# Sums of squares behind the next tile, and two or four blocks per operation in the sweeps of a two-layer decoder step

## The chip, the cores and the metric

The kernel runs on the 8 cores of one Trainium2 chip. Each of the four prompts is shared by two cores: the even core has its first 1024 tokens and 64 sample tokens (8 sequences of 8), the odd core has the other 1024 with 130 tokens in front of them for the convolution and the window. Nothing is exchanged between cores. The metric is device time in microseconds of the slowest core.

## The reference

One step of a trunk of two layers, model width 2048, FFN width 5632. Only what the change touches, in order, for a layer:

```python
h   = rmsnorm(x, norm_mix[i])               # over 2048 features
mix = concat([tok_mixer(h), cross_attention(h)])
x   = x + mix @ w_out                       # 2048 x 2048
h   = rmsnorm(x, norm_ffn[i])
x   = x + (silu(h @ w_gate) * (h @ w_up)) @ w_down
# rmsnorm(x, g) = x * rsqrt(mean(x*x) + 1e-6) * g
```

After layer 0, x is normed for layer 1 ("n1" below); after layer 1 it is normed with norm_final ("fin") and stored.

## The kernel before

Everything is kept transposed: features lie on the 128 partitions in 16 blocks c (or d), tokens lie along the free axis. The residual `xT` is fp32, 16 blocks by 1088 tokens on an even core (1154 on an odd one). Tokens are worked in three tiles ti of 364, 364 and 360 columns on an even core (386, 384, 384 or 342, 342, 340 on an odd one). `make_plan` writes one list of steps by hand; each engine's program walks the same list and issues what is its own, with waits on semaphores. So the order of steps is the order of every engine's queue, and an engine that waits at one step holds all its later ones.

A sweep (line 378) is the last part of a product that adds into `xT`. There are four: p2 of layer 0 and 1 (6 of the 16 input blocks of the output projection, so 6 matmuls a block) and dn of layer 0 and 1 (the last 4 input blocks of the down projection, 4 matmuls a block). For each tile and output block d it does this: PE makes the product in a PSUM bank of the pool "G" (six banks); DVE adds the bank to `xT[:, d]` (line 1560); ACT squares the new `xT[:, d]` into a bf16 buffer, one of six (step "sq", line 1272); PE multiplies the square by a matrix of ones, which sums over the partitions into the bank of ("stat", nid) (step "one", line 1038). The sums stay three squares behind, and are all made up for at block 15 (line 190). Then comes `root` (line 200): ACT takes Ln and then Exp of -0.5 times it, which gives 1/rms for each token. The tile's 16 applications (step "app", line 1511) go on the list `pending`; one is run after each block of the next tile, two from block 8 on (`run`, line 210). An application is one DVE operation: block times gain (one value per partition, `gvec`) times root.

The sets normed are ("ffn", l, ti) in p2, ("n1", ti) in dn of layer 0 and ("fin", ti) in dn of layer 1. ("fin", ti) is applied in place on `xT`, and after each four blocks SP stores them (step "yout"). What is left pending of the last tile is run right after the sweep: before the first products of the FFN, before the keys of layer 1, or as the kernel's last work.

In ffn (line 435) the first two blocks of gate and up are made tile by tile as steps "g" (ACT: silu into `sg`) and "u" (DVE: product); after them come the steps "hx", sums of halves of the normed input on DVE, and a Strassen-like scheme of the remaining blocks, which ends in dn. The tensors sbe_rx, sbe_ra, sbe_rb, sbe_rc, sbe_rn and sbe_rs in the rows are the regions of an even core: rx is `xT`, ra and rb hold inputs and results in bf16, rc scratch, rn roots and two buffers of squares, rs weights. Helpers record the operations of several steps under one line: L915 is every plain group of matmuls, L1047 the sums of squares, L1412 every `tensor_tensor`, L1415 every `scalar_tensor_tensor`, L1221 every ACT operation.

Of the kernel before, what the change touches and what calls it, by code (L numbers as in the profile page):

```python
# [5 lines left out]
F32 = mybir.dt.float32  # L6
# [3 lines left out]
ALU = mybir.AluOpType  # L10
# [3 lines left out]
NF = 44  # L14
# [17 lines left out]
class Core:  # L32
# [22 lines left out]
    "pool_p", "pool_conv", "pool_qs",  # L55
# [3 lines left out]
class Marks:  # L59
# [8 lines left out]
    def done(self, ins, sem, key, by=1):  # L68
        self.n[sem] = self.n.get(sem, 0) + by
        assert self.at.get(key, (sem, self.n[sem])) == (sem, self.n[sem]), key  # L70
        self.at[key] = (sem, self.n[sem])
        ins.then_inc(self.sems[sem], by)

# [26 lines left out]
class Plan:  # L100
# [89 lines left out]
    def square(self, nid, c):  # L190
        m = self.norms[nid]
        if c == 0:
            self.take(("stat", nid), "N")
        self.entry("sq" + m["bufs"], m["nbufs"], (nid, c))
        self.step("sq", nid, c)
        m["got"].append(c)
        while len(m["got"]) > (m["nbufs"] // 2 if c < 15 else 0):
            self.step("one", nid, m["got"].pop(0))

# [4 lines left out]

    def apply(self, nid, c):
        self.step("app", nid, c)
        if nid[0] == "fin" and c % 4 == 3:
            self.step("yout", nid[1], c)
# [6 lines left out]
def make_plan(core):  # L215
# [162 lines left out]
    def sweep(kind, nid, TL, nk, weights, after=None):  # L378
        for ti in range(3):
            for d in range(16):  # L380
                p.dense(kind + (ti, d), nk, *weights)
                if nid:
                    p.square(nid + (ti,), d)
                    p.run(2 if d >= 8 else 1)
            if nid:
                p.run(len(p.pending))
                p.root(nid + (ti,))
                p.pending += [(nid + (ti,), c) for c in range(16)]
            if after and ti == 0:
                after()  # L390
# [44 lines left out]
    def ffn(l, TL, pool, nid):  # L435
# [35 lines left out]
        for ti in range(3):  # L471
            for j in range(2):
                p.dense(("g", l, j, ti), 16, ("wg", l, j))
                p.entry("sg", 2, (l, j, ti))
                p.dense(("u", l, j, ti), 16, ("wu", l, j))
                if ti:
                    p.step("hx", l, (6, 1, 7, 3)[2 * ti + j - 2])
            if ti:
                for name in (("E2", "D6"), ("E1", "E5", "D7"))[ti - 1]:
                    sums(gm[0][0], name)  # L480
# [62 lines left out]
    p.run(len(p.pending))  # L543
# [3 lines left out]
    p.run(len(p.pending))  # L547
    p.pools["G"] = [0, 1, 2]
    p.step("caches")
    for ti in range(3):  # L550
        for gp in range(2):
            p.dense(("k", ti, gp), 16, ("awin", gp))
    p.step("kout")
# [60 lines left out]
    p.run(len(p.pending))  # L614
    p.pools["G"] = [0, 1, 2, 3, 4, 5]
    ffn(1, T1, "f1", ("fin",))
    p.run(len(p.pending))
# [60 lines left out]
def build():  # L678
# [66 lines left out]
    def program(core):  # L745
# [29 lines left out]
        rr = [view("RN", 4 * TW + 4 * TW * i, (TW,), F32) for i in range(2)]  # L775
        rmem = view("RN", 12 * TW, (256,), F32)
# [25 lines left out]
        sg = [view("RC", 1600 * i, (400,), F32) for i in range(2)]  # L802
# [75 lines left out]
        def root_of(nid):  # L878
            return rmem if nid[0] == "m0" else rr[p.ring["rr", nid][0]]

# [338 lines left out]
        def scalar(e, q):  # L1219
            def copy(out, in_, func=AF.Copy, **kw):  # L1220
                return e.activation(out=out, in_=in_, func=func, **kw)  # L1221
# [48 lines left out]
            for s in p.steps:  # L1270
# [15 lines left out]
                elif kind == "root":  # L1286
# [8 lines left out]
                    done(copy(out, out, AF.Exp, scale=-0.5), "act_root", s)  # L1295
                elif kind == "qm" and s[1] and s[2] % 2:
# [42 lines left out]
                elif kind == "g":  # L1339
                    _, l, f, ti = s  # L1340
                    a, b = (TB, T1)[l][ti]
                    i_, old = p.ring["sg", s[1:]]
                    if old is not None:
                        q.wait_ge(("out", ("u",) + old))
# [65 lines left out]
        def vector(e, q):  # L1410
# [94 lines left out]
            for s in p.steps:  # L1505
# [54 lines left out]
                elif kind in ("p1", "p2", "dn"):  # L1560
# [536 lines left out]
```

## Time and profile before

| | us |
|---|---|
| median of 3 timed runs | 2787.1 |
| lowest and highest of them | 2685.96, 2945.15 |
| the profiled execution | 2682.57 |
| its span on core 2, the slowest | 2681.0 |
| spans of the even cores | 2678.6 to 2681.0 |
| spans of the odd cores | 2654.9 to 2656.8 |
| PE busy, core 2 | 2603.3 (97%) |
| DVE busy | 1785.4 (67%) |
| ACT busy | 516.0 (19%) |
| POOL busy | 678.3 (25%) |

The span goes from the first to the last instruction of a core. Busy times are those of core 2. The mean granted clock of TensorE was 0.993 of full speed on the even cores and 0.994 on the odd ones.

### The profile page before, as it was taken

How to read it: one execution, taken by the hardware profiler on the slowest of the kernel's cores; microseconds unless marked ns; L12 is line 12 of the kernel's file. 1: busy time of each engine (PE TensorE's matmuls, PEld its weight loads, DVE VectorE, ACT ScalarE, POOL GpSimd, SP SyncE). 2: the span in 40 equal slices, each digit the busy share in tenths (PEclk: the TensorE clock that was granted, in tenths of full speed). 3: DMA queues.
4: the chain of work that ended last, by engine and by line, in shares of the span. 5: the costliest groups of instructions: out<-in, count | busy, mean ns of one | idle time of the engine just before them, and what ended most of it. 6: DMA issues, size and time to landing. Idle time of an engine off the chain costs nothing.

```text
span 2681.0 us, 56012 instructions; the slowest of 8 cores (2654.9 to 2681.0 us)
## 1 busy us (share of the span) xinstructions
PE 2603.3 (97%) x20834; PEld 1969.6 (73%) x20836; DVE 1785.4 (67%) x3055; ACT 516.0 (19%) x1362; POOL 678.3 (25%) x962
## 2 busy tenths in 40 slices
PE   5999999999999999999989989999999999999996
PEld 2666666688888888888856655568888888888883
DVE  2434434778777786877773467577777778677777
ACT  3223201210110101011043455331011010101104
POOL 0013211004032130403203666300403214040320
PEclk9999999999999999999999999999999999999998
DMA  8675547144445454444544642604454544445444
GB/s 196 119 127 95 89 57 133 33 79 77 83 77 88 74 95 80 79 80 80 91 107 81 113 68 38 124 17 83 77 95 72 88 80 81 86 75 92 72 64 134
DMA packets 80189, 232.86 MB, mean 87 GB/s; under 512 B 11488, under 2 KB 24352, under 8 KB 79904
## 3 DMA queue, kind: packets, MB, share of 16 engines
q0 software_dynamic: 61648, 204.79, 45.0%
q1 hardware_dynamic: 18272, 24.41, 3.0%
q8 instruction: 178, 2.92, 0.4%
q14 instruction: 91, 0.75, 0.1%
HBM read 424.80 MB, written 11.11 MB: 163 GB/s over the span
## 4 chain that ended last, share of the span: by engine, by line
PE 92%; DVE 4%; DMA 2%; issue 1%; ACT 0%; SPq 0%; DVEq 0%; POOL 0%; ACTq 0%; POOLq 0%
PE bank L1141 40%; PE bank L915 28%; PE bank L1193 19%; PE bank L1047 1%; PE bank L1058 1%; DMA sbe_rx<-xe 1%; DVE sbe_rx L1412 1%; DVE sbe_rx L1415 1%; DVE sbe_rb L1415 0%; PE bank L980 0%; DMA sbe_rs<-conv_w_in 0%; PE bank L935 0%; DVE sbe_rc L1412 0%; DVE bank L1429 0%; PE bank L1008 0%
## 5 line engine op out<-in xcount | busy, mean ns | idle before, releaser
L1412 DVE TENSOR_TENSOR sbe_rx<-sbe_rx,bank 128x544 f32<-128x544 f32 (+2 forms) x848 | 547.3, 654 | 199.3 <-PE bank L915 121.6
L1412 DVE TENSOR_TENSOR sbe_rc<-sbe_rc,bank 128x544 f32<-128x544 f32 (+3 forms) x552 | 382.8, 696 | 427.6 <-PE bank L1141 307.3
L1221 ACT ACTIVATE sbe_rc<-bank 128x544 f32<-128x544 f32 (+7 forms) x248 | 139.9, 566 | 1599.3 <-PE bank L1141 1044.2
L915 PE MATMUL bank<-sbe_ra,sbe_rs 128*128 128x364 bf16 (+2 forms) x2512 | 401.6, 317 | 1.2 <-ACT sbe_ra L1221 0.6
L915 PEld LDWEIGHTS bank<-sbe_ra,sbe_rs 128*128 128x128 bf16 x2512 | 242.0, 98 | 139.4 <-issue 9.2
L915 PE MATMUL bank<-sbe_rb,sbe_rs 128*128 128x364 bf16 (+1 forms) x1680 | 272.4, 318 | 0.2 <-issue 0.2
L1141 PE MATMUL bank<-sbe_ra,sbe_rc 128*128 128x272 bf16 x2016 | 254.1, 279 | 0.0
L1141 PE MATMUL bank<-sbe_rb,sbe_rc 128*128 128x272 bf16 x2016 | 254.1, 279 | 0.0
L915 PEld LDWEIGHTS bank<-sbe_rb,sbe_rs 128*128 128x128 bf16 x1680 | 161.3, 98 | 94.2 <-issue 4.7
L1141 PE MATMUL bank<-sbe_ra,sbe_rs 128*128 128x272 bf16 x1792 | 225.9, 279 | 0.5 <-DVE sbe_rc L1412 0.5
L1141 PE MATMUL bank<-sbe_rb,sbe_rs 128*128 128x272 bf16 x1776 | 223.8, 279 | 0.5 <-DVE sbe_rc L1412 0.5
L1141 PEld LDWEIGHTS bank<-sbe_rb,sbe_rc 128*128 128x128 bf16 x2016 | 197.3, 98 | 36.3
L1141 PEld LDWEIGHTS bank<-sbe_ra,sbe_rc 128*128 128x128 bf16 x2016 | 197.3, 98 | 36.3
L1853 POOL TENSOR_SCALAR sbe_rc<-sbe_rc,sb_st 128x128 bf16<-128x128 bf16 (+2 forms) x256 | 168.5, 672 | 169.2 <-DVE sb_st L1464 72.0
L1141 PEld LDWEIGHTS bank<-sbe_ra,sbe_rs 128*128 128x128 bf16 x1792 | 175.3, 98 | 32.9 <-issue 0.7
L1141 PEld LDWEIGHTS bank<-sbe_rb,sbe_rs 128*128 128x128 bf16 x1776 | 173.7, 98 | 32.7 <-issue 0.7
L1193 PE MATMUL bank<-sbe_rc 128*128 128x272 bf16 x1280 | 164.6, 279 | 0.9
L1412 DVE TENSOR_TENSOR sbe_rc<-sbe_rs 128x1024 bf16<-128x1024 bf16 x216 | 147.6, 684 | 0.0
L1193 PEld LDWEIGHTS bank<-sbe_rc 128*128 128x128 bf16 x1280 | 124.5, 98 | 26.3 <-issue 3.6
L1770 POOL DMA_DIRECT2D sbe_rs<-w_gate x80 | 43.4, 543 | 385.5 <-PE bank L1141 219.6
L1412 DVE TENSOR_TENSOR sbe_rs<-sbe_rs 128x1024 bf16<-128x1024 bf16 (+1 forms) x202 | 127.4, 657 | 0.0
L1802 POOL TENSOR_TENSOR sbe_rc<-sbe_rs 128x512 bf16<-128x512 bf16 x70 | 80.5, 1150 | 165.5 <-PE bank L1193 119.6
(195 smaller groups left out, 3292.8 us busy)
## 6 DMA issues: line engine op xcount, KB each, us to landing
sbe_rs<-w_gate POOLq DMA_DIRECT2D x80, 512.0 KB, 5.9
sbe_rs<-w_up POOLq DMA_DIRECT2D x77, 512.0 KB, 6.1
sbe_rs<-w_down_pairs POOLq DMA_DIRECT2D x70, 512.0 KB, 6.3
sbe_rs<-conv_w_in POOLq DMA_DIRECT2D x37, 512.0 KB, 9.6
sbe_rs<-w_out_a POOLq DMA_DIRECT2D x32, 320.0 KB, 4.3
sbe_rs<-attn_w_in POOLq DMA_DIRECT2D x20, 512.0 KB, 7.0
sbe_rx<-xe SPq DMA_DIRECT2D x8, 728.0 KB, 12.9
y<-sbe_rx SPq DMA_DIRECT2D x8, 728.0 KB, 4.0
```

Of the source, the lines that this page charges most:

```text
L915: i = e.matmul(out, lhsT=lhs(k), rhs=rhs(k), start=k == 0, stop=k == n - 1)
L1047: i = e.matmul(bk(("stat", nid))[:, :b - a], lhsT=onesb[:], rhs=buf[:, :b - a], start=c == 0, stop=c == 15)
L1058: i = e.matmul(bk(("qm", ti, j))[:, 0:b - a], lhsT=W(("cin", 36 + j), (16, 128))[:, k, :], rhs=bigA[:, k, a:b], start=k == 0, stop=k == 15)
L1141: i = e.matmul(banks[b0 + j][:, 0:n], lhsT=wt[:, k, :], rhs=(X7[l][k // 4][:, k % 4, n * j:n * j + n] if i_ == 7 else x[:, k, n * j:n * j ...
L1193: i = e.matmul(banks[b0 + j][:, 0:n], lhsT=wt(k), rhs=x(k, n * j, n * j + n), start=opens and k == 0, stop=k == 3, skip_group_check=not opens)
L1221: return e.activation(out=out, in_=in_, func=func, **kw)
L1412: return e.tensor_tensor(out=out, in0=a, in1=b, op=op)
L1415: return e.scalar_tensor_tensor(out=out, in0=a, scalar=s_, in1=b, op0=op0, op1=op1)
L1770: done(e.dma_start(out=out, in_=src), "w_" + sl, ("w", k), 16)
L1802: done(e.tensor_tensor(out=s1, in0=blocks[:, 2, :], in1=blocks[:, 3, :], op=ALU.add), "pool_ds", s + ("S1",))
L1853: i = e.tensor_scalar(out=v, in0=v, scalar1=s_[:, 16 + hd:17 + hd], scalar2=None, op0=ALU.mult)
```

## The change

In all four sweeps, block 15 no longer makes up for the last sums of squares: three stay open. The new `close` makes them, takes the root and lists the applications. It is called behind the second block of the next tile (d == 1), for the last tile behind the first "g" product of the FFN, behind the first key product ("k", 0, 0), or at the kernel's end. In the FFN the 16 pending applications are then run 8 at a time behind the two "u" products of tile 0.

In dn alone, DVE adds two output blocks in one operation over a pair of banks (behind the odd block), and the two squares follow it. Also in dn alone, for blocks 0 to 11 of tiles 0 and 1, and for blocks 8 to 15 of ("fin", 2), an application is split: ACT multiplies the block by its gain (step "xg", fp32, into `XG` of eight blocks for n1, in place for fin), and behind the fourth one DVE multiplies four blocks by the root (step "app4", the root repeated over the four). The buffer `sg` moves to another offset, with a wait in layer 1 for stores long issued.

```diff
+    def same(self, key, other):
+        self.at[key] = self.at[other]
...
-    def square(self, nid, c):
+    def square(self, nid, c, keep=0):
...
-        while len(m["got"]) > (m["nbufs"] // 2 if c < 15 else 0):
+        while len(m["got"]) > (m["nbufs"] // 2 if c < 15 else keep):
             self.step("one", nid, m["got"].pop(0))
+
+    def close(self, nid):
+        for c in self.norms[nid]["got"]:
+            self.step("one", nid, c)
+        self.root(nid)
+        self.pending += [(nid, c) for c in range(16)]
...
+    def four(self, nid, c):
+
+        if nid == ("fin", 2):
+            return c >= 8
+        return nid[0] in ("n1", "fin") and nid[1] < 2 and c < 12
+
     def apply(self, nid, c):
-        self.step("app", nid, c)
+        if self.four(nid, c):
+            if nid[0] == "n1":
+                self.entry("xg", 8, (nid, c))
+            self.step("xg", nid, c)
+            if c % 4 == 3:
+                self.step("app4", nid, c - 3)
+        else:
+            self.step("app", nid, c)
...
     def sweep(kind, nid, TL, nk, weights, after=None):
+        if kind[0] == "dn":
+            p.turn["G"] = 0
         for ti in range(3):
             for d in range(16):
                 p.dense(kind + (ti, d), nk, *weights)
-                if nid:
-                    p.square(nid + (ti,), d)
-                    p.run(2 if d >= 8 else 1)
-            if nid:
-                p.run(len(p.pending))
-                p.root(nid + (ti,))
-                p.pending += [(nid + (ti,), c) for c in range(16)]
+                if ti and d == 1:
+                    p.close(nid + (ti - 1,))
+                if kind[0] == "p2":
+                    p.square(nid + (ti,), d, 3)
+                elif d % 2:
+                    p.square(nid + (ti,), d - 1)
+                    p.square(nid + (ti,), d, 3)
+                p.run(2 if d >= 8 else 1)
+            p.run(len(p.pending))
...
                 p.dense(("g", l, j, ti), 16, ("wg", l, j))
+                if ti == 0 and j == 0:
+                    p.close(("ffn", l, 2))
                 p.entry("sg", 2, (l, j, ti))
                 p.dense(("u", l, j, ti), 16, ("wu", l, j))
+                if ti == 0:
+                    p.run(8)
...
             p.dense(("k", ti, gp), 16, ("awin", gp))
+            if (ti, gp) == (0, 0):
+                p.close(("n1", 2))
+                p.run(len(p.pending))
...
     ffn(1, T1, "f1", ("fin",))
+    p.close(("fin", 2))
     p.run(len(p.pending))
...
+                elif kind == "xg":
+                    nid, c = s[1:]
+                    a, b = p.norms[nid]["tile"]
+                    q.wait_ge(("gvec",))
+                    if nid[0] == "n1":
+                        old = p.ring["xg", (nid, c)][1]
+                        if old is not None:
+                            q.wait_ge(("app",) + old)
+                        q.wait_ge(("mm", ("sp", "wu", 0, NF - 2, ORDER[-1])))
+                    else:
+                        q.wait_ge(("one", nid, c))
+                    done(copy(scaled(nid, c, 1), xT[:, c:c + 1, a:b], scale=gvec[:, p.norms[nid]["gi"], c:c + 1]), "act_xg", s)
...
+                elif kind == "app4":
+                    nid, c = s[1:]
+                    a, b = p.norms[nid]["tile"]
+                    q.wait_ge(("root", nid))
+                    q.wait_ge(("xg", nid, c + 3))
+                    root = rows[p.ring["rr", nid][0]][:, :, 0:b - a].to_broadcast([128, 4, b - a])
+                    done(tt(dst_of(nid)[:, c:c + 4, a:b], scaled(nid, c, 4), root, ALU.mult), "dve_h", ("app", nid, c + 3))
+                    for k in range(c, c + 3):
+                        m.same(("app", nid, k), ("app", nid, c + 3))
+                elif kind == "dn":
+                    _, l, gi, ti, d = s
+                    a, b = (TB, T1)[l][ti]
+                    if d % 2:
+                        first = ("dn", l, gi, ti, d - 1)
+                        two = pairs[p.bank[first] // 2][:, :].rearrange("p (a b) -> p a b", a=2)[:, :, 0:b - a]
+                        q.wait_ge(("mm", s))
+                        done(tt(xT[:, d - 1:d + 1, a:b], xT[:, d - 1:d + 1, a:b], two, ALU.add), "dve_out", ("out", s))
+                        m.same(("out", first), ("out", s))
```

## Rows read from the trace of the kernel before

**Rows 1.** The page's head and busy times.
```profile
span 2681.0 us, 56012 instructions; the slowest of 8 cores (2654.9 to 2681.0 us)
...
PE 2603.3 (97%) x20834; PEld 1969.6 (73%) x20836; DVE 1785.4 (67%) x3055; ACT 516.0 (19%) x1362; POOL 678.3 (25%) x962
```

**Rows 2.** PE in order of time, dn sweep of layer 0: start, us, operation.
```profile
1337.27 2.63 PE L915 MATMUL bank<-sbe_ra,sbe_rs 128*128 128x364 bf16 x16 [0.58 <-DVE sbe_ra L1412]
...
1347.74 0.78 PE L915 MATMUL bank<-sbe_ra,sbe_rs 128*128 128x364 bf16 x4
...
1348.51 0.78 PE L915 MATMUL bank<-sbe_ra,sbe_rs 128*128 128x364 bf16 x4
...
1350.88 2.63 PE L915 MATMUL bank<-sbe_ra,sbe_rs 128*128 128x364 bf16 x16
...
1369.42 2.60 PE L915 MATMUL bank<-sbe_ra,sbe_rs 128*128 128x360 bf16 x16
...
1386.80 14.91 PE L915 MATMUL bank<-sbe_rb,sbe_rs 128*128 128x364 bf16 x96
```

**Rows 3.** Stretches: length, busy PE, PEld, DVE, ACT, POOL; clock; DMA; GB/s.
```profile
1349.30:1368.00 18.70, 14.41 (x81) 7.09 (x79) 15.47 (x33) 9.95 (x19) 0.00 (x0) 1.00 0.22 66
2630.00:2648.80 18.80, 15.10 (x81) 0.99 0.50 147
2648.80:2651.00 2.20, 2.20 (x9) 0.50 0.62 110
```

**Rows 4.** DVE in order of time, dn sweep of layer 0.
```profile
1349.40 0.53 DVE L1412 TENSOR_TENSOR sbe_rx<-sbe_rx,bank 128x364 f32<-128x364 f32 x1 [0.24 <-PE bank L915]
...
1375.60 0.59 DVE L1415 SCALAR_TENSOR_TENSOR sbe_rb<-sbe_rx,sb_gvec,sbe_rn 128x364 bf16<-128x364 f32 x1
1376.11 0.52 DVE L1412 TENSOR_TENSOR sbe_rx<-sbe_rx,bank 128x360 f32<-128x360 f32 x1
1376.55 0.59 DVE L1415 SCALAR_TENSOR_TENSOR sbe_rb<-sbe_rx,sb_gvec,sbe_rn 128x364 bf16<-128x364 f32 x1
```

**Rows 5.** PE in order of time, end of p2 and start of FFN, layer 0.
```profile
498.85 1.14 PE L1047 MATMUL bank<-sbe_rc,sb_onesb 128*128 128x360 bf16 x3
...
500.79 2.63 PE L915 MATMUL bank<-sbe_rb,sbe_rk 128*128 128x364 bf16 x16
...
520.52 2.60 PE L915 MATMUL bank<-sbe_rb,sbe_rk 128*128 128x360 bf16 x16
```

**Rows 6.** ACT in order of time, dn sweep of layer 0.
```profile
1350.08 0.51 ACT L1221 ACTIVATE sbe_rc<-sbe_rx 128x364 bf16<-128x364 f32 x1 [0.27 <-DVE sbe_rx L1412]
1351.13 1.28 ACT L1221 ACT_TABLE_LOAD   x1 [0.54 <-PE bank L1047]
1352.42 0.47 ACT L1221 ACTIVATE sbe_rn<-bank 128x364 f32<-128x364 f32 x1
1352.99 0.51 ACT L1221 ACTIVATE sbe_rn<-sbe_rn 128x364 f32<-128x364 f32 x1
...
1384.50 1.82 ACT L1221 ACTIVATE sbe_rc<-sbe_rx 128x360 bf16<-128x360 f32 x4 [0.96 <-DVE sbe_rx L1412]
```

**Rows 7.** Groups by shape, whole span: count, busy us, mean ns, idle before.
```profile
L1412 DVE TENSOR_TENSOR sbe_rx<-sbe_rx,bank 128x544 f32<-128x544 f32 x560 | 397.2, 719 | 76.9 <-PE bank L1193 76.9
L1412 DVE TENSOR_TENSOR sbe_rx<-sbe_rx,bank 128x364 f32<-128x364 f32 x192 | 100.6, 530 | 90.2 <-PE bank L915 89.6 <-issue 0.3
L1412 DVE TENSOR_TENSOR sbe_ra<-sbe_rb 128x4352 bf16<-128x4352 bf16 x2 | 4.8, 2421 | 0.0
L1221 ACT ACTIVATE sbe_rc<-sbe_rc,sb_convw 128x364 f32<-128x364 f32 x24 | 14.4, 598 | 47.8 <-DVE sbe_rc L1412 47.8
```

**Rows 8.** PE, then DVE, in order of time, dn sweep of layer 1.
```profile
2629.99 2.63 PE L915 MATMUL bank<-sbe_rb,sbe_rs 128*128 128x364 bf16 x16
...
2648.82 4.04 PE L915 MATMUL bank<-sbe_rb,sbe_rs 128*128 128x360 bf16 x16
...
2668.56 8.15 DVE L1415 SCALAR_TENSOR_TENSOR sbe_rx<-sbe_rx,sb_gvec,sbe_rn 128x360 f32<-128x360 f32 x16 [2.37 <-ACT sbe_rn L1221]
```

More of the change, by code:

```diff
@@ L54 @@
     "dve_out", "dve_h", "dve_stat", "dve_conv", "dve_hm", "dve_const", "dve_pt", "dve_merge", "dve_p",
-    "pool_p", "pool_conv", "pool_qs",
+    "pool_p", "pool_conv", "pool_qs", "act_xg",
 ]
@@ L542, in make_plan @@
     sweep(("p2", 0), ("ffn", 0), TB, 6, ws)
-    p.run(len(p.pending))
     ffn(0, TB, "f0", ("n1",))
     p.use("c", [("awin", k) for k in range(4)])
-    p.run(len(p.pending))
     p.pools["G"] = [0, 1, 2]
@@ L613, in make_plan @@
     sweep(("p2", 1), ("ffn", 1), T1, 6, ws, att_over)
-    p.run(len(p.pending))
     p.pools["G"] = [0, 1, 2, 3, 4, 5]
     ffn(1, T1, "f1", ("fin",))
+    p.close(("fin", 2))
     p.run(len(p.pending))
@@ L775, in program @@
         rr = [view("RN", 4 * TW + 4 * TW * i, (TW,), F32) for i in range(2)]
+        rows = [view("RN", 4 * TW + 4 * TW * i, (1, TW), F32) for i in range(2)]
+        XG = [view("RC", 19200 + 6400 * i, (4, 400), F32) for i in range(2)]
         rmem = view("RN", 12 * TW, (256,), F32)
@@ L801, in program @@
         DS = [[view("RC", EO + 3072 * i + 1024 * j, (4, 128)) for j in range(3)] for i in range(2)]
-        sg = [view("RC", 1600 * i, (400,), F32) for i in range(2)]
+        sg = [view("RC", TO + 1600 * i, (400,), F32) for i in range(2)]
         KT = view("RC", 0, (2, core.keys))
@@ L879, in root_of, with scaled @@
             return rmem if nid[0] == "m0" else rr[p.ring["rr", nid][0]]
+        def scaled(nid, c, n):
+            a, b = p.norms[nid]["tile"]
+            if nid[0] == "fin":
+                return xT[:, c:c + n, a:b]
+            i_ = p.ring["xg", (nid, c)][0]
+            return XG[i_ // 4][:, i_ % 4:i_ % 4 + n, 0:b - a]
         def feat(nid, c):
@@ L1342, in scalar @@
                     i_, old = p.ring["sg", s[1:]]
+                    if l:
+                        stored(q, 1)
                     if old is not None:
@@ L1559, in vector @@
                     done(i, "dve_out", ("out", s))
-                elif kind in ("p1", "p2", "dn"):
+                elif kind == "app4":
+                    nid, c = s[1:]
+                    a, b = p.norms[nid]["tile"]
+                    q.wait_ge(("root", nid))
[13 more added lines that the diff above has]
+                        m.same(("out", first), ("out", s))
+                elif kind in ("p1", "p2"):
                     l = s[1]
```

## The prediction, made blind

> **What bounds it now.** I read the page first, then the waits by stage, then the order of instructions on each engine around the sweeps. The page gives a span of 2681.0 us and a busy PE for 2603.3 of them [rows 1], so whatever is to be won is PE's 78 idle us, and whatever makes PE wait elsewhere is lost in full. The profiled execution took 2682.57 us, 1.6 above its span; I sum against it. The three timed runs go from 2685.96 to 2945.15 with a median of 2787.1; the profiled one agrees with the lowest to 0.13%, so my number is for an execution like that. The even cores end last (the slowest at 2681.0, the fastest odd one at 2654.9 [rows 1]), so I follow core 2.
>
> The change touches four sweeps: second half of the output projection (p2) and of the down projection (dn), in each layer. In a dn tile each block is 4 matmuls and one matmul that sums squares, 0.155 us apart (16 in 2.63 with the last one's 0.31): blocks start 0.77 us apart (1347.74 to 1348.51), 12.4 us for 16 [rows 2]. The first tile runs at that pace. The next two take 18.5 (1350.88 to 1369.42) and 17.4 us (to 1386.80) [rows 2], and in the stretch from 1349.3 to 1368 DVE is busy for 15.5 of 18.7 us and ACT for 10.0 [rows 3]. The DVE rows say why [rows 4]: one addition and one application of the norm start 0.95 us apart (0.44 and 0.51), two applications make it 1.46. Sixteen of both are 15.2 us, and PE follows. So DVE bounds these tiles. In p2 a block is 1.08 us of PE and DVE keeps up; PE stands only at the tile's edge, for the last squares [rows 5].
>
> **The tile's edges.** The last sums now stand behind two blocks of the next tile. Before, the four sums at a p2 edge took from 498.85 to 500.79 [rows 5] where four starts of 0.155 us are 0.62: 1.32 us lost. The five other edges lose 1.13, 1.13, 1.14, 1.13 and 1.31 by the same reading. Sum -7.2 us for both layers. Does the root, now later, stop anything? In p2 the applications start about 2 us later, but 16 x 0.95 = 15.2 us of DVE fits a tile of 17.4, banks are six, and PE needs nothing of it before the next stage. At the seam with the FFN the order on ACT becomes silu, root, silu: two more table loads of 1.28 us [rows 6]. The silu of the first block is ready at about 2.7 us from the seam, so load, silu, load and root end at about 7, and 16 applications in two lots with two products between them end at about 16; PE asks for that tile after 19.8 (500.79 to 520.52 [rows 5]). Nothing, and if that cover were gone, at most the 2.6 us of two loads a layer.
>
> **Durations of the new operations.** An addition of 364 columns takes 530 ns and one of 544 takes 719 [rows 7], 1.05 ns a column: two blocks (728) take 0.91, and 0.82 start to start. Eight save 8 x 0.06 = 0.5 us a tile only. The multiplication of four blocks by the root (1456 fp32 columns) isn't in the trace. By that slope it takes 1.67 us, 1.58 start to start, against 4 x 0.51 = 2.04. Its bounds: 0.81 at the rate of the bf16 row (2421 ns for 4352 columns [rows 7]), and 2.36, four times 590. I take 1.58, as the fp32 rows on the same two tiles are the nearest. The new scaling on ACT has a row of its own kind, a copy with a scale per partition, fp32 to fp32, 364 columns: 598 ns [rows 7], where Exp without one takes 0.51 us [rows 6]. Squares run 0.44 apart (four in 1.82 us [rows 6]); I take 0.53 for the scaling, with 0.44 and 0.60 as bounds.
> The Trainium skill (ScalarE: Activation LUTs, What ACT_TABLE_LOAD costs) puts about 93 ns on each per-partition pointer operand and lets neighbours overlap by the same; the two rows differ by 0.09 us, which agrees. By its figures the scaling would run at 0.49 and the sum below would be 2 us less.
>
> **The dn tiles, in order of time.** Throughput alone looks good: DVE 8 x 0.82 + 3 x 1.58 + 4 x 0.51 = 13.3 us, ACT 16 x 0.44 + 12 x 0.53 + 1.1 for the root = 14.5, PE 12.4. But the orders are fixed. On ACT: root, squares 0 and 1, scalings 0 and 1, squares 2 and 3, scalings 2 and 3, squares 4 and 5, and so on. On DVE: addition (0,1), addition (2,3), multiplication 0-3, addition (4,5), addition (6,7), multiplication 4-7, addition (8,9), multiplication 8-11, application 12, addition (10,11), applications 13 to 15, additions (12,13) and (14,15). The multiplication waits for scaling 3, which ACT gives after eight operations; addition (4,5) is queued behind it on DVE; square 4 on ACT waits for that addition; and scaling 7 is behind square 4. The two engines take turns instead of working side by side. Queued behind it all is PE, which wants square 4 before it goes on to block 8.
> Handovers by rows: from DVE's end to a square 0.15 (1349.93 to 1350.08); from a square's end to PE 0.14 (1350.59 to the sum one slot ahead of 1350.88); from PE to ACT 0.09 (that sum's end to 1351.13), and I take the same from ACT to DVE; from the end of a block's starts on PE to DVE 0.27 (1348.51 + 0.62 to 1349.40) [rows 2, 4, 6]. With T the start of the tile's first block on PE, in the second tile:
> the two blocks end at 1.24, the three sums at 1.87; table load, Ln and Exp take 2.37 [rows 6], to 4.33, and the next operation starts 0.1 ahead of that; the eight ACT operations end at 4.23 + 4 x 0.44 + 4 x 0.53 + 0.06 = 8.17.
> One turn is 0.09 + 1.58 + 0.91 + 0.15 + 3.94 = 6.67: scaling 7 ends at 14.84.
> The next turn has five operations behind the addition (one scaling is done while ACT waits): 2.73 + 2.53, scaling 11 at 20.10.
> Then multiplication, application, addition, three applications, addition, handover: 0.09 + 1.58 + 0.51 + 0.82 + 1.53 + 0.91 + 0.15 = 5.59 to square 12, 0.65 to its sum, 0.16 for it: 26.5, where the next tile starts. PE at full clock is ready earlier at each of these points.
> The third tile has no table load (root 1.08 [rows 6]): 1.3 less, 25.2. Together 51.7 against 35.9 before (1350.88 to 1386.80): +15.8 in layer 0. After it the keys start at once, as they did; the third tile's applications end some 12.6 us after that, and PE's last matmul that needs one comes at about 12.6 too: nothing. The first tile pays 0.1 us a pair for the longer addition and gains its edge: 13.5 against 13.6.
> In layer 1 the end counts: before, 2629.99 to 2676.71 is 46.7 us [rows 8]. Now 51.7, then last squares, sums and root to 2.8, eight applications 4.1 and two multiplications 3.3: 61.9, so +15.2. The scalings hide behind the eight applications. The last store is as large as before and keeps its price.
>
> **PE's clock.** Before, the clock was granted at 1.00 and 0.99 in these tiles, but after the tile from 2630 to 2648.8, in which PE was busy 15.1 of 18.8 us, it stood at 0.50 (1.2 instead of 2.4 GHz) [rows 3], and 16 matmuls took 4.04 us against 2.63 [rows 8, 2]. The new tiles hold PE's 12.4 us of work in some 26, so I expect more of that. At half clock the first two blocks and sums cost 1.4 to 1.7 us more a tile and blocks 14 and 15 about 1.2: at most 5.3 a sweep, at least 0. I take the middle, 2.5 a sweep, as only part of the stretch should be slow: +5.0.
>
> **Sum.** 2682.57 - 7.2 + 15.8 + 15.2 + 5.0 = 2711.4, so 2711 us, 1.1% slower. Bounds: clock -5 to +6; scaling, 11 on the path in each of 4 tiles, -4 to +3; multiplication, 3 in each of 4 tiles, -9 to +9 (0.77 less or 0.78 more each). Not all at one end: 2692 to 2730.
>
> **Rivals.** *Throughput decides* (0.12): DVE and ACT overlap and the busiest sets the tile. Then two tiles take 14.5 each and one table load, 30.3, then 1.2 to where PE goes on: -4.4 a sweep, with -0.7 at the end and -7.2: 2682.57 - 16.7 = 2666. For it: DVE at 83% in these tiles [rows 3]. Against it: it needs an order that the queues don't have.
> The Trainium skill (Perfetto Trace Analysis, Optimizing Scalar/DVE Operations) has both rules: group operations where the engine is saturated, break them up where it isn't but makes bubbles on others. The first gives this rival's time, the second my forecast's sign; the stretch at 83% is near enough to saturation that the page alone doesn't decide.
> *Turns are shorter* (0.07): a turn is real, but ACT gets its squares early enough to save a third of it; each of the four tiles loses 5 to 8 us less than I reckon, 2679 to 2691. Against it: no second addition is ahead of a multiplication.
> *Past 2%* (0.05): the four-block operation with a repeated root runs at half rate, 3.1 us and not 1.58. Twelve on the path: +18, more idle PE and full half clock +6: 2735 and up. It decides from 3.2 us each. Against it: fp32 rows of DVE keep 1.02 to 1.05 ns a column whatever the shape.
> *The change doesn't do what it says*: the last sums still stop PE, because square 15 isn't ready after two blocks. In p2 they come 1.9 us later where 1.3 were missing; it can't cost over 1 us.
>
> **Chances and range.** My case 0.76; rivals as given. The range of 80% takes my case's bounds and part of the shorter turns: 2684 to 2733. A difference under 2% (54 us) is about what a measurement here can't tell from none: faster by over 2% 0.01, within 0.93, slower 0.06.
>
> **What would show it.** In the profile after: additions of 2 x 364 columns at 0.91 us and multiplications of 1456 at 1.67; on DVE in the second dn tile a wait for ACT of 3 to 4 us ahead of each of the first two multiplications, and on ACT a wait for DVE of some 2.7 ahead of squares 4 and 8; second and third dn tile 25 to 29 us on PE; no wait at p2's edges; clock of 0.5 in places. I am wrong if those tiles take under 18 us, if the multiplication isn't 1.5 to 1.8, or if the FFN's start stalls.

## The result and the profile after

| | before | after |
|---|---|---|
| the profiled execution, us | 2682.57 | 2712.81 |
| its span (core 2 in both) | 2681.0 | 2711.3 |
| median of the timed runs, one chip | 2736.53 | 2711.73 |
| lowest | 2682.43 | 2710.26 |
| ratio after / before, 95% interval | | 1.0101 [1.0071, 1.0130] |

The change makes the kernel 1.0% slower, about 27 us, and the interval ends well away from no change. The two medians seem to say the opposite, because two of the four timed runs before (2787.1 and 2945.15 us) and one of the four after (2821.31) ran slower for a reason outside the kernels; the ratio compares the others.

The page's head and busy times, which answer to [rows 1]: DVE works 10.3 us less, ACT 26.1 us more, and PE is busy 8.7 us longer with the same matmuls, since more of them ran at half clock.

```profile
span 2711.3 us, 55846 instructions; the slowest of 8 cores (2686.1 to 2711.3 us)
...
PE 2612.0 (96%) x20834; PEld 1973.1 (73%) x20836; DVE 1775.1 (65%) x2965; ACT 542.1 (20%) x1422; POOL 676.2 (25%) x962
```

**PE in the dn sweep of layer 0** (start, us, operation; answers to [rows 2]). The first products of each tile and the first key product give the tile times: 13.65 (1333.13 to 1346.78), 26.35 (to 1373.13) and 25.59 us (to 1398.72), where they were 13.61, 18.54 and 17.38. In the second tile the first two blocks (1346.78) and the three late sums come first; the row at 1348.72 is the third and fourth block. PE waits for a square (releaser ACT) up to 3.9 us at a time.

```profile
1333.13 2.63 PE L956 MATMUL bank<-sbe_ra,sbe_rs 128*128 128x364 bf16 x16 [0.58 <-DVE sbe_ra L1467]
1336.40 0.32 PE L1088 MATMUL bank<-sbe_rn,sb_onesb 128*128 128x364 bf16 x1 [0.64 <-ACT sbe_rn L1262]
...
1346.78 1.40 PE L956 MATMUL bank<-sbe_ra,sbe_rs 128*128 128x364 bf16 x8
...
1348.72 1.39 PE L956 MATMUL bank<-sbe_ra,sbe_rs 128*128 128x364 bf16 x8
...
1358.21 0.32 PE L1088 MATMUL bank<-sbe_rc,sb_onesb 128*128 128x364 bf16 x1 [2.87 <-ACT sbe_rc L1262]
...
1373.13 1.86 PE L956 MATMUL bank<-sbe_ra,sbe_rs 128*128 128x360 bf16 x8
...
1395.47 0.46 PE L1088 MATMUL bank<-sbe_rn,sb_onesb 128*128 128x360 bf16 x1 [3.92 <-ACT sbe_rn L1262]
...
1398.72 3.95 PE L956 MATMUL bank<-sbe_rb,sbe_rs 128*128 128x364 bf16 x16
```

**Stretches of the dn sweep and the keys' start** (columns as in [rows 3]). The first cut lies at the third block of tile two, behind the late sums: the first stretch is tile one and 1.94 us more, the second is tile two without them. In the second stretch DVE is busy 12.85 of 24.41 us and ACT 14.11: neither is the bound by throughput, where DVE was busy 15.47 of 18.70 before [rows 3]. The clock column falls to 0.83 and, at the first keys, to 0.69.

```profile
1333.13:1348.72 15.59, 14.53 (x89) 8.28 (x89) 8.94 (x11) 7.22 (x16) 0.49 (x1) 1.00 1.05 294
1348.72:1373.13 24.41, 14.15 (x70) 7.30 (x70) 12.85 (x15) 14.11 (x29) 0.00 (x0) 0.88 0.00 1
1373.13:1398.72 25.59, 16.72 (x81) 8.92 (x80) 13.85 (x16) 13.69 (x30) 0.00 (x0) 0.83 0.00 1
1398.72:1403.00 4.28, 4.28 (x21) 2.36 (x20) 0.62 (x1) 1.13 (x3) 2.44 (x5) 0.69 0.65 118
```

**DVE, then ACT, in order of time, second tile** (answers to [rows 4, 6]). Read the two together. DVE stands 3.83 us until ACT has scaled block 3, then multiplies (1.67) and adds two pairs (1.73). Only the first of these additions, ended at about 1357.5, releases ACT, which had stood 2.69 us; it then works through eight operations while DVE stands 3.03 us. One turn, from multiplication to multiplication, is 1361.31 - 1354.97 = 6.34 us for four blocks, where the two engines' work in it is 3.3 and 3.7 us: they nearly add up, since only the second addition overlaps with ACT's work.

```profile
1350.22 0.91 DVE L1467 TENSOR_TENSOR sbe_rx<-sbe_rx,bank 128x728 f32<-128x728 f32 x1 [1.02 <-PE bank L956]
1354.97 1.67 DVE L1467 TENSOR_TENSOR sbe_rb<-sbe_rc,sbe_rn 128x1456 bf16<-128x1456 f32 x1 [3.83 <-ACT sbe_rc L1262]
1356.56 1.73 DVE L1467 TENSOR_TENSOR sbe_rx<-sbe_rx,bank 128x728 f32<-128x728 f32 x2
1361.31 1.67 DVE L1467 TENSOR_TENSOR sbe_rb<-sbe_rc,sbe_rn 128x1456 bf16<-128x1456 f32 x1 [3.03 <-ACT sbe_rc L1262]
```
```profile
1357.56 0.90 ACT L1262 ACTIVATE sbe_rc<-sbe_rx 128x364 bf16<-128x364 f32 x2 [2.69 <-DVE sbe_rx L1467]
1358.37 1.07 ACT L1262 ACTIVATE sbe_rc<-sbe_rx,sb_gvec 128x364 f32<-128x364 f32 x2
1359.35 0.89 ACT L1262 ACTIVATE sbe_rc<-sbe_rx 128x364 bf16<-128x364 f32 x2
1360.14 1.56 ACT L1262 ACTIVATE sbe_rc<-sbe_rx,sb_gvec 128x364 f32<-128x364 f32 x3
...
1363.96 0.90 ACT L1262 ACTIVATE sbe_rn<-sbe_rx 128x364 bf16<-128x364 f32 x2 [2.26 <-DVE sbe_rx L1467]
```

**PE at the end of p2** (answers to [rows 5]). One sum still waits 0.23 us for its square; the FFN's first product starts 0.37 us after it, and the three sums left open run behind that product in 0.62 us with no wait.

```profile
495.81 0.31 PE L1088 MATMUL bank<-sbe_rc,sb_onesb 128*128 128x360 bf16 x1 [0.23 <-ACT sbe_rc L1262]
496.18 2.63 PE L956 MATMUL bank<-sbe_rb,sbe_rk 128*128 128x364 bf16 x16
498.64 0.62 PE L1088 MATMUL bank<-sbe_rc,sb_onesb 128*128 128x360 bf16 x3
```

**DVE at the kernel's end** (answers to [rows 8]): eight applications, then two multiplications of 1440 columns.

```profile
2698.81 4.12 DVE L1470 SCALAR_TENSOR_TENSOR sbe_rx<-sbe_rx,sb_gvec,sbe_rn 128x360 f32<-128x360 f32 x8 [2.77 <-ACT sbe_rn L1262]
2702.85 3.22 DVE L1467 TENSOR_TENSOR sbe_rx<-sbe_rx,sbe_rn 128x1440 f32<-128x1440 f32 x2
```

**Where the 30.3 us of the span went, core 2.** Up to the step behind the first FFN products of layer 0 the kernel gains 4.2 (530.28 to 526.12). Of this 1.2 is there before the p2 sweep starts (445.57 and 444.36), where the even cores of the kernel before lie 2.9 us apart, so it can't be put down to the change; 2.9 is p2 with the seam behind it (84.71 to 81.76 us). The dn sweep of layer 0 loses 16.1 (49.53 to 65.59). From the keys to the second dn sweep it loses 1.9 (1386.80 to 2615.93 is 1229.13 us, now 1398.72 to 2629.78, 1231.06), in which p2 of layer 1 with its seam gains 2.7 (84.73 to 82.03). These two gains are the same within 0.1 us on all four even cores. The dn sweep of layer 1, with its last applications, loses 15.5 (2615.93 to 2676.71 is 60.78 us; 2629.78 to 2706.07 is 76.29), and what follows the last operation of DVE loses 0.9. Sum: -4.2 + 16.1 + 1.9 + 15.5 + 0.9 = +30.2, up to rounding.

### The profile page after: what moved, and what is told of

Read it like the earlier page. It is cut to its first block, busy times and chain, and to the rows that moved or that the text cites. A ratio compares the mean times of both kernels' runs of the same rounds, so it can differ in the third digit from the quotient of the medians.

```text
span 2711.3 us, 55846 instructions; the slowest of 8 cores (2686.1 to 2711.3 us)
## 1 busy us (share of the span) xinstructions
PE 2612.0 (96%) x20834; PEld 1973.1 (73%) x20836; DVE 1775.1 (65%) x2965; ACT 542.1 (20%) x1422; POOL 676.2 (25%) x962
## 3 DMA queue, kind: packets, MB, share of 16 engines
q1 hardware_dynamic: 18272, 24.41, 3.0%
## 4 chain that ended last, share of the span: by engine, by line
PE 92%; DVE 3%; issue 2%; DMA 1%; ACT 1%; SPq 0%; DVEq 0%; POOL 0%; ACTq 0%; POOLq 0%
PE bank L1182 40%; PE bank L956 28%; PE bank L1234 19%; PE bank L1088 1%; DMA sbe_rx<-xe 1%; PE bank L1099 1%; DVE sbe_rx L1467 1%; ACT sbe_rc L1262 1%; PE bank L1021 0%; PE bank L976 0%; DVE sbe_rc L1467 0%; DVE sbe_ra L1470 0%; ACT sbe_rn L1262 0%; DVE sbe_rb L1470 0%; DVE bank L1484 0%
## 5 line engine op out<-in xcount | busy, mean ns | idle before, releaser
L1467 DVE TENSOR_TENSOR sbe_rx<-sbe_rx,bank 128x544 f32<-128x544 f32 (+4 forms) x800 | 541.5, 685 | 201.4 <-PE bank L956 124.2
L1234 PEld LDWEIGHTS bank<-sbe_rc 128*128 128x128 bf16 x1280 | 124.4, 98 | 26.5 <-issue 3.6
```

The lines of the kernel that those rows point to most:

```text
L1234: i = e.matmul(banks[b0 + j][:, 0:n], lhsT=wt(k), rhs=x(k, n * j, n * j + n), start=opens and k == 0, stop=k == 3, skip_group_check=not opens)
L1467: return e.tensor_tensor(out=out, in0=a, in1=b, op=op)
```

## The experiments

The theory to test: the two dn sweeps lose because ACT and DVE take turns. The multiplication of four blocks stands in DVE's queue ahead of the next additions and waits for scalings that stand in ACT's queue behind squares, which need those additions. The rivals: the pairs alone do it; the four-block size does it; any split costs more than it saves; PE's clock does it. All edits are against the changed kernel. "dn tiles" below are the three tiles of the dn sweep of layer 0, on the slowest core of each profiled execution, each from its first product to that of the next. The stretches shown are cut as above, at the third block of tile two (in e6_twice at its first). The expectations call these stretches tiles: the 15.6 and 24.4 us of the changed kernel that they name are 13.65 and 26.35 by tile. The sum over a sweep is the same either way.

**e1_edges**: late sums at all edges, but no pairs and no split.

```diff
     def four(self, nid, c):
-        if nid == ("fin", 2):
-            return c >= 8
-        return nid[0] in ("n1", "fin") and nid[1] < 2 and c < 12
+        return False
...
-                if kind[0] == "p2":
+                if True:
                     p.square(nid + (ti,), d, 3)
...
-                elif kind == "dn":
+                elif kind == "dn" and False:
...
-                elif kind in ("p1", "p2"):
+                elif kind in ("p1", "p2", "dn"):
```

> The change without its dn part: the last sums stand behind the next tile's second block in all four sweeps, but dn adds, squares and applies block by block, as before the change. Theory (turns between DVE and ACT cost the time): no turns are left, DVE bounds the second and third dn tile again with its 15.2 us of work and a root that comes some 2 us later, so these tiles take 17 to 19 us each and the edges of p2 give 7 us; ratio to before 0.994 to 0.998 (2667 to 2677 us). Rival (the later root is what stops the dn tiles): second and third dn tile at 21 us and more, ratio 1.000 or above.

Measured: ratio to before 0.9973 [0.9961, 0.9984], median 2676.71 us. The stretches (columns as in [rows 3]):

```profile
1334.50:1348.21 13.71, 13.71 (x88) 8.53 (x89) 10.21 (x20) 8.11 (x17) 0.49 (x1) 1.00 1.15 327
1348.21:1364.64 16.43, 12.57 (x72) 6.21 (x70) 13.90 (x30) 8.64 (x16) 0.00 (x0) 1.00 0.02 8
1364.64:1381.60 16.96, 14.29 (x82) 7.25 (x81) 15.62 (x33) 8.88 (x19) 0.55 (x2) 1.00 0.00 1
```

The tiles take 12.02 (the second starts at 1346.52), 18.12 and 16.96 us, together 47.10 us against 49.53 before and 65.59 after: the late sums are worth 2.4 us in this sweep, and the whole loss lies in the pairs and the split. DVE is busy 13.90 of 16.43 us in the second stretch, so this kernel is bound as the one before was. It is faster than both kernels, by 0.3% against the one before.

**e3_pairs**: pairs, no split (`four` returns False, nothing else).

> The change without the split of the applications: additions of two blocks and two squares behind them stay, each block is applied in one DVE operation with gain and root. Theory (turns): DVE waits for ACT only at the root, so second and third dn tile take 16 to 19 us; the first stays at 15.6 as in the changed kernel; ratio 0.993 to 0.999. Rival (adding in pairs holds the squares back and is what costs the time): tiles at 22 us and more, ratio 1.005 or above.

Measured: 0.9998 [0.9987, 1.0009], median 2683.44 us.

```profile
1333.72:1349.32 15.60, 14.53 (x89) 8.28 (x90) 8.95 (x11) 7.22 (x16) 0.49 (x1) 1.00 1.04 294
1349.32:1366.14 16.82, 11.82 (x70) 6.41 (x70) 14.48 (x24) 8.37 (x17) 0.00 (x0) 1.00 0.01 1
1366.14:1383.49 17.35, 13.63 (x81) 7.45 (x81) 14.98 (x25) 8.14 (x19) 0.59 (x2) 1.00 0.01 1
```

The tiles take 13.66 (the second starts at 1347.38), 18.76 and 17.35 us, together 49.77. The pairs cost 2.7 us a sweep against e1_edges, 1.6 of them in the first tile, where nothing is applied yet and DVE is busy for only 8.95 of 15.60 us: a square can't start before both blocks are there, and PE waits for it. In the two other tiles they cost 0.6 and 0.4. The ratio lies just above the 0.993 to 0.999 that I expected. Without the split 15.8 of the 18.5 us that lie between e1_edges and the changed kernel are gone.

**e4_split**: the split, with single additions and squares.

```diff
-                if kind[0] == "p2":
+                if True:
                     p.square(nid + (ti,), d, 3)
...
-                elif kind == "dn":
+                elif kind == "dn" and False:
...
-                elif kind in ("p1", "p2"):
+                elif kind in ("p1", "p2", "dn"):
```

> The change without the additions of two blocks: each block is added and squared by itself, the applications are split between ACT and DVE with four blocks in one multiplication. Theory (turns): a turn is 0.09 + 1.58 + 0.53 + 0.15 + 3.8 us, 6.1 to 6.3 instead of 6.4, so the second and third dn tile stay at 22 to 26 us; ratio 1.005 to 1.011. Rival (pairs): 17 to 19 us a tile and a ratio of 0.999 or less.

Measured: 1.0068 [1.0043, 1.0092], median 2704.30 us.

```profile
1333.70:1347.41 13.71, 13.71 (x88) 8.53 (x89) 10.19 (x20) 8.11 (x17) 0.49 (x1) 1.00 1.21 330
1347.41:1369.72 22.31, 14.44 (x71) 7.04 (x69) 13.15 (x21) 13.71 (x29) 0.00 (x0) 0.88 0.01 4
1369.72:1393.05 23.33, 14.83 (x81) 7.52 (x80) 14.57 (x24) 13.92 (x31) 0.31 (x1) 0.94 0.01 1
```

The tiles take 12.02, 24.00 and 23.33 us, together 59.35. The first, which has no split, is as short as in e1_edges; the two others are slow. The split alone costs 12.3 us a sweep, the pairs alone 2.7, both together 18.5: 3.5 us come from their meeting in one queue.

**e2_late**: every operation of the changed kernel is kept, only the place of the multiplication changes: it is issued behind the next pair addition and its squares.

```diff
             if c % 4 == 3:
-                self.step("app4", nid, c - 3)
+                self.late.append((nid, c))
+                if nid == ("fin", 2):
+                    self.flush()
...
                     p.square(nid + (ti,), d, 3)
+                    p.flush()
```

> The whole change, with one order altered: the multiplication of four blocks is issued on DVE behind the addition of the pair that follows, not ahead of it. Operations, sizes and counts are the same. Theory (turns): ACT gets its squares while it scales, DVE and ACT overlap, and the second and third dn tile fall from 24.4 and 25.6 us to 15 to 18, near ACT's own work of 14 us and the root; ratio to before 0.990 to 0.996. Rival (the operations themselves cost too much, or PE's clock does): the tiles stay above 22 us and the ratio above 1.006.

Measured: 1.0029 [1.0018, 1.0040], median 2692.53 us. DVE in the second tile (core 4), then the second and third stretches, and the third on core 2:

```profile
1353.67 0.91 DVE L1478 TENSOR_TENSOR sbe_rx<-sbe_rx,bank 128x728 f32<-128x728 f32 x1 [2.39 <-PE bank L967]
1355.12 1.67 DVE L1478 TENSOR_TENSOR sbe_rb<-sbe_rc,sbe_rn 128x1456 bf16<-128x1456 f32 x1 [0.54 <-ACT sbe_rc L1273]
1356.71 1.73 DVE L1478 TENSOR_TENSOR sbe_rx<-sbe_rx,bank 128x728 f32<-128x728 f32 x2
1359.75 1.68 DVE L1478 TENSOR_TENSOR sbe_rb<-sbe_rc,sbe_rn 128x1456 bf16<-128x1456 f32 x1 [1.31 <-ACT sbe_rc L1273]
```
```profile
1348.87:1367.64 18.77, 11.83 (x70) 6.40 (x70) 13.38 (x15) 13.91 (x29) 0.00 (x0) 1.00 0.01 1
1367.64:1388.63 20.99, 15.31 (x82) 8.10 (x82) 13.76 (x15) 13.69 (x32) 2.19 (x5) 0.91 0.04 5
...
1367.64:1387.04 19.40, 13.46 (x82) 7.47 (x82) 13.76 (x15) 13.77 (x32) 2.28 (x5) 1.00 0.05 6
```

The first tile is 13.65 us, as in the changed kernel. The waits ahead of the multiplications fall from 3.83 and 3.03 us to 0.54 and 1.31, tiles two and three together from 51.9 to 41.7 us, and the time by 0.7%, with the same operations on each engine. That shows the turns: order alone is worth 10.2 us a sweep. But the two tiles take 20.7 and 21.0 us where I had expected 15 to 18, and the kernel is not faster than before, where I had expected 0.990 to 0.996: a shorter wait stays, and the pairs' cost with it. On core 4 a part is PE's clock: its third tile opens with a pair of blocks at half clock (2.61 us, on core 2 1.38) and takes 20.99 us, on cores 2 and 6 19.40 and 19.31.

**e5_single**: after each scaling DVE multiplies that one block; the pairs stay.

```diff
-            if c % 4 == 3:
-                self.step("app4", nid, c - 3)
+            self.step("app4", nid, c)
...
-                    q.wait_ge(("xg", nid, c + 3))
...
-                    done(tt(dst_of(nid)[:, c:c + 4, a:b], scaled(nid, c, 4), root, ALU.mult), "dve_h", ("app", nid, c + 3))
...
+                    q.wait_ge(("xg", nid, c))
+                    done(tt(dst_of(nid)[:, c, a:b], scaled(nid, c, 1)[:, 0, :], root_of(nid)[:, :b - a], ALU.mult), "dve_h", ("app", nid, c))
```

> The changed kernel with its multiplications of four blocks broken into single ones: DVE multiplies each block by the root as soon as ACT has scaled it; pair additions, squares and scalings as in the change. Theory (turns): the additions still stand behind multiplications that wait for ACT, now once a pair, 0.09 + 0.45 + 0.91 + 0.15 + 1.9 us, 3.5 a pair or 7.0 for four blocks where the change has 6.4, so second and third dn tile stay at 23 to 27 us and the ratio to before at 1.009 to 1.013. Rival (the coarse operation is what holds things up, smaller ones let work be done sooner): tiles of 17 to 21 us, ratio 0.998 to 1.004.

This run gives no ratio; its lowest time was 2715.39 us, 1.3% above the lowest of the kernel before on that chip (2679.41). In the profiled execution core 2 took 2739.7 us and the other even cores 2708.2 to 2712.9, so only single tiles are read from it. The first two dn tiles of core 2 ran at full clock:

```profile
1361.14:1377.02 15.88, 14.53 (x89) 8.33 (x89) 8.95 (x11) 7.22 (x16) 0.49 (x1) 1.00 0.99 289
1377.02:1401.50 24.48, 11.82 (x70) 6.41 (x70) 14.39 (x24) 14.24 (x29) 0.00 (x0) 1.00 0.00 1
```
```profile
1381.95 0.90 DVE L1466 TENSOR_TENSOR sbe_rx<-sbe_rx,bank 128x728 f32<-128x728 f32 x1
1384.45 1.03 DVE L1466 TENSOR_TENSOR sbe_rb<-sbe_rc,sbe_rn 128x364 bf16<-128x364 f32 x2 [1.59 <-ACT sbe_rc L1261]
1385.39 0.91 DVE L1466 TENSOR_TENSOR sbe_rx<-sbe_rx,bank 128x728 f32<-128x728 f32 x1
```

By tile the second takes 26.42 us (from 1375.08), on cores 4 and 6 26.92 and 26.52, and in the changed kernel 26.35: four small multiplications in place of a large one don't shorten it. With one block each the long turn (one a four) becomes a short one for every pair, since each multiplication still stands ahead of the addition that ACT needs next.

**e6_twice**: the changed kernel, with each dn product of tiles two and three made twice, the first copy overwritten. The output is unchanged; PE has 128 more matmuls a sweep, and less idle time.

```diff
+                    if ti:
...
+                        for k in range(4):
+                            e.matmul(bk(s)[:, 0:b - a], lhsT=ws[k // 2][:, k % 2, c:c + 128], rhs=RING[l][:, k, a:b], start=k == 0, stop=k == 3)
                     group(s, bk(s)[:, 0:b - a], 4, lambda k: ws[k // 2][:, k % 2, c:c + 128], lambda k: RING[l][:, k, a:b], keys)
```

> The changed kernel with each product of the second and third dn tile made twice into the same bank (the second run of four matmuls starts the bank anew, so the result is the same): PE has 22 us of work in these tiles and not 12. Theory (PE's idle lowers its clock, and that costs beyond the tiles): the clock stays at 1.00 in the tiles and the first key product takes 2.6 us and not 3.95; what PE adds to the path in the tiles (1.2 us at each start, about 1 at each end) and what the clock gives back nearly cancel, ratio 1.008 to 1.014. Rival (the clock falls for another reason): the granted clock stays under 0.95 in the tiles and the ratio rises above 1.014.

Measured: 1.0144 [1.0114, 1.0173], lowest 2719.51 us, just above the range that I expected. Tiles two and three, from first product to first product, the first keys, and the first key product:

```profile
1348.57:1377.62 29.05, 24.52 (x145) 14.47 (x145) 13.71 (x16) 15.12 (x32) 0.00 (x0) 0.94 0.14 44
1377.62:1404.32 26.70, 22.45 (x147) 13.96 (x145) 13.85 (x16) 13.80 (x30) 0.00 (x0) 1.00 0.00 1
1404.32:1408.60 4.28, 4.28 (x30) 2.74 (x28) 0.87 (x1) 2.33 (x5) 2.44 (x5) 1.00 0.43 56
```
```profile
1404.32 2.63 PE L956 MATMUL bank<-sbe_rb,sbe_rs 128*128 128x364 bf16 x16
```

The multiplications and squares stand in the same order, but PE is busier: the clock stays at 1.00 in the third tile and at the keys, though not in the second tile (0.94, where I had expected 1.00), and the first key product takes 2.63 us on all four even cores, where the changed kernel's took 3.95 and 3.82 on two of them. So the lower clock at the keys follows from the idle PE. Its price there is small. From the first key to the next dn sweep the four even cores take 1227.0 us on average (1225.4 to 1229.0), in the changed kernel 1228.9 (1228.1 to 1231.1), before 1229.5 (1227.3 to 1232.4). As the extra products lengthen tiles two and three by 2.7 and 1.1 us (29.05 for 26.35, 26.70 for 25.59), the whole is slower.

**e8_even**: single additions and squares, one scaling in each block, and the four-block multiplication behind the next addition: the best order that I could find for the split. The additions are single as in e4_split, the late multiplication is made as in e2_late. **e9_even8**: the same with only blocks 0 to 7 split (`c < 8` for `c < 12` in `four`).

```diff
+                if kind[0] == "dn":
+                    p.square(nid + (ti,), d, 3)
+                    p.flush()
+                elif kind[0] == "p2":
...
-                p.run(2 if d >= 8 else 1)
+                p.run(2 if kind[0] == "p2" and d >= 8 else 1)
```

> A version meant to keep the gain and lose the turns: edges as in the change, additions and squares block by block, one scaling a block on ACT, and each multiplication of four blocks issued behind the addition that follows its last scaling. Theory (turns): DVE has 16 x 0.44 + 3 x 1.58 + 4 x 0.51 = 13.8 us a tile and ACT 14, and neither waits for the other for long, so second and third dn tile take 14.5 to 17 us; ratio 0.993 to 0.998. Rival (any split between ACT and DVE costs more than it saves): 18 us and more a tile, ratio over 0.999.

> As the version before it, but only blocks 0 to 7 of the first two dn tiles are split, 8 to 15 are applied in one operation each: ACT has 12 us of work a tile, DVE 14.2. Theory (turns, and ACT as the fuller engine): a little faster than with 12 blocks split or equal, tiles of 14.5 to 16.5 us, ratio 0.993 to 0.998. Rival (the split doesn't pay): both stand at or above the version with the edges alone, 0.997.

Measured: e8_even 1.0039 [1.0007, 1.0070], median 2688.20 us; e9_even8 1.0001 [0.9987, 1.0014], lowest 2682.86 us. Both were expected at 0.993 to 0.998, and both missed. The dn tiles of e8_even take 12.02, 18.07 and 20.70 us, those of e9_even8 12.02, 18.72 and 19.84. DVE, then ACT, of e8_even in the third tile:

```profile
1374.74 1.84 DVE L1482 TENSOR_TENSOR sbe_rx<-sbe_rx,bank 128x360 f32<-128x360 f32 x4
1378.27 1.68 DVE L1482 TENSOR_TENSOR sbe_rb<-sbe_rc,sbe_rn 128x1456 bf16<-128x1456 f32 x1 [1.69 <-ACT sbe_rc L1277]
```
```profile
1373.35 0.58 ACT L1277 ACTIVATE sbe_rc<-sbe_rx,sb_gvec 128x364 f32<-128x364 f32 x1
1375.41 0.50 ACT L1277 ACTIVATE sbe_rc<-sbe_rx 128x360 bf16<-128x360 f32 x1 [1.49 <-DVE sbe_rx L1482]
```

The turn is still there, and shorter: ACT waits 1.49 us until DVE is through its multiplication, and DVE waits 1.69 until ACT has scaled the last block. While DVE multiplies for 1.6 us no addition comes, and the engines don't make the gap good. The second tile equals that of e1_edges (18.07 and 18.12), the third is 3.7 us longer. So in none of the orders tried does the split pay against e1_edges (0.9973); "any split costs more than it saves" is borne out for the kernels with a split that were run, and not shown for others.

## Why the prediction was right and wrong

**The step that failed** is the last sentence on chances: "A difference under 2% (54 us) is about what a measurement here can't tell from none." The runs resolve the difference to 0.3%: 1.0101 [1.0071, 1.0130] is a clear slowdown, and the intervals of the other kernels reach 0.1 to 0.3% to either side. I had taken the spread of the three timed runs before, 2686 to 2945 us, as the noise, although my own reading summed against the profiled execution, which agrees with the lowest run to 0.13%. With that reading the 1.1% of my sum was a forecast of "slower", and I should have put it so; "within 2%" with 0.93 said nothing of use. For the same reason 2711, set against the medians of 2787.1 and 2736.5, looks like a gain, which it never was.

**The sum** forecast +28.8 us over the profiled execution of before, 2711.4 us; the profiled execution after took 2712.81, +30.2. Its terms, for both layers, on core 2:

| term | forecast | measured |
|---|---|---|
| p2, with its seam to the FFN | -7.2 | -2.9 - 2.7 = -5.6 |
| ahead of p2 of layer 0 | 0 | -1.2 |
| dn, first tiles (13.5 for 13.6, left out of the sum) | 0 | 0.0 - 0.4 |
| dn, the rest of both sweeps | +31.0 | +16.0 + 15.9 = +31.9 |
| PE's clock inside the tiles | +5.0 | within the line above |
| keys to p2 of layer 1 | 0 | +4.2 |
| FFN of layer 1, and the end | 0 | +0.4 + 0.9 |

The near hit is partly luck: dn with its clock was reckoned 4 us too dear and the edges 1.6 too good, and 5.5 us came from places that stood at nothing.

**The edges.** Between the tiles of p2 the gain is what I reckoned (18.41 to 17.30 us a tile at the second edge). The last edge of each p2 sweep was mis-sized: "1.32 us lost" was taken as won in full, but 0.7 us were won in layer 0, where one sum still waits for its square, and 0.5 in layer 1, where the FFN's first product waits 0.53 us for DVE. "No wait at p2's edges" holds only between tiles.

**The turns were right**, in place, order and nearly in size. Forecast: waits of DVE of 3 to 4 us ahead of the first two multiplications, measured 3.83 and 3.03; of ACT some 2.7 us ahead of squares 4 and 8, measured 2.69 and 2.26; a turn of 6.67 us, measured 6.34; the second tile 26.5 us and the third 25.2, measured 26.35 and 25.59. e2_late shows that order makes them. The Trainium skill (Perfetto Trace Analysis, Optimizing Scalar/DVE Operations) advises larger operations on a saturated engine and smaller ones where an unsaturated engine makes bubbles on others. In the runs neither rule decides here: DVE's busy time fell with the grouping (15.47 us in 18.70 [rows 3] to 12.85 in 24.41) while the tile grew from 18.54 to 26.35 us, and breaking the multiplication up again (e5_single) left it at 26.42. What decided was which operation stands ahead of which in two queues that wait for each other.

**The durations.** The pair addition took 0.91 us (910 ns, as forecast) and the multiplication of 1456 columns 1.67 (1.675), so the rival *past 2%*, which needed 3.2 us each, is out. The scaling starts 0.49 us apart, not 0.53: that is the pace of the Trainium skill (ScalarE: Activation LUTs, What ACT_TABLE_LOAD costs), a fixed part of 93 ns for a pointer operand and an overlap as large. With it a turn comes 0.16 us lower (an estimate: four scalings of 0.04), nearer to the 6.34 measured; here the page was better than my choice.

**First tiles.** "The first tile pays 0.1 us a pair for the longer addition and gains its edge: 13.5 against 13.6" came out at 13.65, but by two errors that cancel. The edge gains 1.6 us (12.02 in e1_edges and e4_split, without pairs), of which 0.5 are sums that now stand in the second tile. The pairs take it back at 0.2 us a pair, not 0.1 (13.66 in e3_pairs, without the split). What I left out is that block d - 1 waits for block d before it is added, so that its square is late and PE, which keeps three sums open at most, stands.

**The clock.** The +5.0 us stood for half clock inside the tiles, 2.5 a sweep. The clock did fall, to 0.88 and 0.83 in the two stretches. In the middle of a tile that cost nothing: on core 0 eight products at 1358.47 took 2.63 us where core 2 took 1.40, and its tile is no longer (26.05 us), since PE waits for squares there anyway. At a tile's ends it cost something. The last pair of blocks in tile two, on core 4 and on core 6 of the changed kernel:

```profile
1370.65 2.63 PE L956 MATMUL bank<-sbe_ra,sbe_rs 128*128 128x364 bf16 x8
...
1369.48 1.70 PE L956 MATMUL bank<-sbe_ra,sbe_rs 128*128 128x364 bf16 x8
```

The tile takes 26.74 us on core 4 and 26.06 on core 6. The third tile takes 25.94 on core 6, where its first pair takes 2.33, and 25.41 on core 4, where that takes 1.63; in e2_late such an opening cost 1.6 us. Against the best of these cores, core 2 lost 0.3 and 0.2 us. The last pair of the third tile took 2.6 us on every even core, so what that cost can't be read. At least 0.5 us is there in this sweep, then; whether 2.5 is, stays open. Outside, where PE is the bound, some more came back: the first key product at half clock, 3.95 and 3.82 us for 2.63, on two of the four even cores. Of the +4.2 us that core 2 loses between the keys and p2 of layer 1, the four even cores show 1.7 on average (338.2 us before, 339.9 after), with cores of one kernel up to 5 us apart; how much of it is the change's stays open.

**The rivals.** *Throughput decides* is out (tiles of 26.35 and 25.59 us, not 14.5). *Turns are shorter* would have been 5 to 8 us less in each of four tiles; tiles two and three together are 0.2 us longer than reckoned. *The change doesn't do what it says* is out between the tiles of p2, where the sums run without a wait, and at its ends it costs no more than the 1 us allowed.

## What to carry over

Before an operation is split over two engines with queues in order, write down both queues and look for a cycle: A waits for B's result behind an operation that waits for A. Busy shares don't show it. Smaller operations didn't cure it here; another order did in part. Grouping has a price of its own on an engine that isn't the bound: the first member of a group is late by the time of the others, so it is worth doing only where the consumer has that much slack. And when a forecast is a small per cent, take the resolution from how closely the fastest executions agree, not from the full spread. Mark where a stage begins by counting its products, too: once work moves across a boundary, the instruction that used to stand there is another.

## What the runs showed of the hardware

On DVE, fp32 additions and multiplications of one row shape keep one price by column whatever the grouping: 531 ns for 364 columns, 910 for 728, 1675 for 1456, and they start 0.08 to 0.09 us before the one ahead has ended, so grouping saves about 0.06 us for each operation that goes; an operand repeated four times costs nothing extra. On ACT, a square of 364 columns starts 0.39 to 0.41 us after its predecessor, a scaling with one value per partition holds the queue 0.49 us.

The granted clock went to half (1.2 of 2.4 GHz) in tiles in which PE stood for waits of 1.8 to 3.9 us, and stayed at 1.00 through a wait of 2.70 us when PE was given double products around it (e6_twice, third tile; in its second tile it still fell, to 0.94 on average). Half clock was free while PE waited for squares, and cost up to 0.7 us at the end of a tile and 1.6 us at its start (e2_late, 20.99 us for 19.40). With the same program, two of four cores had the first key product at half clock and two had not, so a single core's trace doesn't show this price well.
